# Three weight tiles of a mixer moved ahead of the transposes of its state matrices, none left in the last two units of its recurrence

## The chip, the cores and the metric

The kernel runs on one core of one Trainium2 chip. The metric is the device time in microseconds (us) of one execution. A core has a matrix engine (TensorE, PE in the profile), a vector engine (VectorE, DVE), an engine for activation functions (ScalarE, ACT), GpSimd (POOL) and SyncE (SP), which here issues the loads of all weights. The engines run side by side and wait for each other on semaphores; PE writes only to PSUM, which has eight banks. 

## The reference

The program is two stacked models on 256 tokens of width 1024. The first block (attention, linear attention, a gated recurrence and a mixture of 32 experts) is not touched. The second has two layers, each a feed-forward net, a mixer and a second feed-forward net. The mixer projects its input with one wide matrix and feeds two branches; cut to what matters here:

```python
proj = u @ w_in
z, xbc, dt_raw, u5, g_a, g_b = jnp.split(proj, SPLITS, axis=-1)
y_a = ssd_branch(z, xbc, dt_raw, ...) @ w_branch_a      # uses silu(z)
y_b = s5_branch(u5, ...) @ w_branch_b
merged = jax.nn.sigmoid(g_a) * y_a + jax.nn.sigmoid(g_b) * y_b

# s5_branch: a complex diagonal recurrence over the tokens
lam_bar = jnp.exp(lam * step)
b_bar = ((lam_bar - 1.0) / lam)[..., None] * lax.complex(b_re, b_im)
bu = jnp.einsum("blgc,gnc->blgn", ug, b_bar)
_, states = lax.associative_scan(combine, (a_elems, bu), axis=1)
y = jnp.real(jnp.einsum("blgn,gcn->blgc", states, c)) + d_skip * uf
```

The projections `z` (8 tiles of 256 columns), `g_a` and `g_b` (4 tiles each) depend on the mixer's input `u` alone, not on the recurrence.

## The kernel before

Each layer's mixer starts with the S5 branch, in this order. `u5_pe` multiplies the four tiles of `u5` into banks 0 to 3; `u5_dve` (L1759) copies them out. Then `s5_params_dve` (L1775 on) computes the recurrence's parameters with many small operations on DVE, with two visits to ACT in `s5_params_act`, scales the matrices B and C (L1831 to L1840) and raises `s5_mats`. `s5_turn_pe` waits for that, transposes the matrices in eight groups of four (L1871), one group for each of the eight PSUM banks, and DVE copies each group out (L1846, L1848) and raises `s5_mats_ready`.

The recurrence itself runs in eight units (four groups of states, two halves of the tokens). In a unit PE multiplies the inputs (`s5_in_mm`, L1898, banks 0 to 3), DVE rotates them (L1990 to L1993), scans (L2013, L2014) and rotates back (L2018 to L2021, `s5_states`), and PE multiplies the states by C (L1929, banks 4 and 5). DVE reads that result in the middle of the next unit (L1959). After units 0, 2 and 4 DVE also makes the phases of the next group (`angles`, L1967 to L1974), from which ACT makes tables (`tables`, L2039 to L2048); `tables(0)` stands ahead of unit 0, and DVE waits for it.

The sixteen tiles of `z`, `g_a` and `g_b` are called side tiles. `side_tile(n)` multiplies tile n (32 matmuls, L472) into bank 6 or 7, and ACT's `side_read(n)` applies silu (L1938, n below 8) or sigmoid (L1942) and frees the bank. Every engine follows its program order, so the place of a side tile in PE's program is written by hand: two in each unit, 2n before and 2n + 1 after the next unit's inputs, and number 15 behind the last unit's C matmuls. After number 15 comes `proj_pe`, whose weights and inputs are prepared by ACT and DVE once `y5_raw` is raised (DVE's last step of S5).

All weights go through a ring of six slots. SP loads tile T when tile T - 6 has been used, so the first two z tiles are on their way before the first u5 tile is multiplied, and the third is released by the first u5 tile.

Of the kernel before, what the change touches and what calls it, by code (L numbers as in the profile page):

```python
# [75 lines left out]
def build(nc, a, out, upto=99):  # L76
    ctx = ExitStack()
    with ctx:  # L78
# [5 lines left out]
        def sem(name):  # L84
            if name not in sems:
                sems[name] = ctx.enter_context(nc.semaphore(name))
            return sems[name]
# [59 lines left out]
        def col(t, c):  # L147
            return t[:, c:c + 1]
# [237 lines left out]
        def load_sqrt():  # L386

            nc.scalar.activation(sqrt_warm, one, ACT.Sqrt)
# [1459 lines left out]
                    ins = v.tensor_scalar(dst, bank(k, 4, P), -1.0, None, ALU.mult)  # L1848
            ins.then_inc(sem("s5_mats_ready"), 1)

        def s5_params_act(act, li):
            act.wait_ge(sem("s5_re"), li + 1)
            nc.scalar.activation(step, step, ACT.Exp).then_inc(sem("s5_step"), 1)
            act.wait_ge(sem("s5_angles"), li + 1)
            nc.scalar.activation(c_mag, c_a, ACT.Exp)
            nc.scalar.activation(c_tanh, c_a, ACT.Tanh, scale=0.5)
            nc.scalar.activation(c_half, c_th, ACT.Sin, scale=TURN / 2)
            nc.scalar.activation(c_sin, c_th, ACT.Sin, scale=TURN)
            nc.scalar.activation(c_t3, c_t3, ACT.Sin, scale=TURN)
            nc.scalar.activation(c_t4, c_t4, ACT.Sin, scale=TURN).then_inc(sem("s5_trig"), 1)  # L1860

        def s5_turn_pe(pe, li):
            pe.wait_ge(sem("s5_mats"), li + 1)
            for k in range(8):
                for q in range(4):
                    T = 4 * (k % 2) + q
                    if k < 4:
                        src = B_nat[k // 2][:, 4 * T:4 * T + 4, :].rearrange("p a b -> p (a b)")
                    else:
                        src = C_nat[k // 2 - 2][:, T, :, :].rearrange("p a b -> p (a b)")  # L1870
                    ins = nc.tensor.transpose(bank(k, 4, P)[:, q, :], src, ident[:])  # L1871
                ins.then_inc(sem("s5_turned"), 1)
# [30 lines left out]
        def side_tile(pe, li, r, n):  # L1903

            if 2 <= n < 10:
                pe.wait_ge(sem("z_read"), li * 8 + n - 1)
            elif n >= 10:
                pe.wait_ge(sem("g_read"), li * 8 + n - 9)
            feature_tile(pe, L_Z + n, r, 6 + n % 2, uT)

        def s5_pe(pe, li, r):
            pe.wait_ge(sem("s5_mats_ready"), li + 1)
            s5_in_mm(pe, li, 0)
            for n in range(UNITS):
                g, c = n // NTC, n % NTC
                side_tile(pe, li, r, 2 * n)
                if n + 1 < UNITS:

                    pe.wait_ge(sem("s5_bu_read"), li * UNITS + n + 1)
                    s5_in_mm(pe, li, n + 1)  # L1920
                    side_tile(pe, li, r, 2 * n + 1)
                pe.wait_ge(sem("s5_states"), li * UNITS + n + 1)

                parts = [work[k] for k in UNIT[n][2]]
                for q in range(2):
                    for k in range(4):
                        for o in range(4):
                            j = slice(32 * o, 32 * o + 32)
                            ins = nc.tensor.matmul(bank(4 + n % 2, 2, TC)[j, q, :], C_T[k // 2][:, 2 * g + q, j],  # L1929
                                                   parts[k][:, o, q, :], start=(k == 0), stop=(k == 3))  # L1930
                ins.then_inc(sem("s5_y"), 1)
            side_tile(pe, li, r, 15)
# [11 lines left out]
        def tile_cols(t, g):  # L1944

            return t[:, 8 * g:8 * g + 8].rearrange("p (q o) -> p o q", q=2)
# [86 lines left out]
        def s5_act(act, li, r):  # L2033
            def tables(g):
                k = g % 2
                act.wait_ge(sem("s5_phase"), li * 4 + g + 1)
                if g > 1:
                    act.wait_ge(sem("s5_states"), li * UNITS + NTC * (g - 1))
                nc.scalar.activation(cos_t[k], phase, ACT.Sin, scale=TURN / 2)  # L2039
                nc.scalar.activation(sin_t[k], phase, ACT.Sin, scale=TURN)  # L2040
                for o in range(4):
                    mag = tile_cols(c_mag, g)[:, o, :].unsqueeze(2).to_broadcast([P, 2, TC])
                    nc.scalar.activation(atab[k][:, o, :, :], mag, ACT.Copy)
                act.drain()
                nc.scalar.activation(cos_t[k], cos_t[k], ACT.Square)
                nc.scalar.activation(atab[k][:, :, :, 0:1], atab[k][:, :, :, 0:1], ACT.Copy, scale=0.0)
                act.drain()
                nc.scalar.activation(cos_t[k], cos_t[k], ACT.Copy, bias=1.0, scale=-2.0).then_inc(  # L2048
                    sem("s5_tables"), 1)

            tables(0)
            for n in range(15):
                if n % 4 == 2 and n < 12:
                    tables(n // 4 + 1)
                side_read(act, li, r, n)


# [430 lines left out]
        @block.scalar  # L2488
        def _(act):
            mod_act(act)  # L2490
            pre_norm_act(act, 0)
            win1_act(act)
            lam_act(act)
            attention_act(act)
            gla_act(act)
            lru_act(act)
            if upto >= 2:
                pre_norm_act(act, 1)
                router_act(act)
                extra = experts_act(act)  # L2500
            if upto >= 3:
                with act.Fori(0, LAYERS) as li:
                    r = li * ROUNDS + extra

                    def gains(name):
                        return lambda k: col(vec2, V2[name] + k)
                    ffn_first_upper(act, L_FFN1, r)
                    load_sqrt()
                    rms_act(act, li * 3 + 2)
                    act.wait_ge(sem("vec2_ready"), li + 1)  # L2510
                    ffn_act(act, L_FFN1, r, li * 2, li * 3 + 2, gains("ffn1_pre_g"), lambda: layer_start_act(act, li))
                    load_sqrt()
                    act.wait_ge(sem("tile_mm"), (li * 2 + 1) * NT + 1)
                    post_norm_act(act, True, li * 3)
                    rms_act(act, li * 3 + 3)
                    mix_u_act(act, li * 3 + 3, gains("mix_pre_g"))
                    s5_params_act(act, li)
                    s5_act(act, li, r)
                    proj_act(act, li, r)
                    ssd_act(act, li, r)  # L2520
                    load_sqrt()
                    split_done(act, li, S_WOUT + 3)
                    post_norm_act(act, False, li * 3 + 1)
                    rms_act(act, li * 3 + 4)
                    ffn_act(act, L_FFN2, r, li * 2 + 1, li * 3 + 4, gains("ffn2_pre_g"))
                    load_sqrt()
                    act.wait_ge(sem("tile_mm"), (li * 2 + 2) * NT + 1)
                    post_norm_act(act, True, li * 3 + 2)
# [49 lines left out]
        @block.tensor  # L2578
        def _(pe):
            mod_pe(pe)  # L2580
            pre_norm_pe(pe, 0)
            win1_pe(pe)
            qk_norm_pe(pe)
            attention_pe(pe)
            oa_mean_pe(pe)
            gla_pe(pe)
            lru_pe(pe)
            wout1_pe(pe)
            if upto >= 2:
                pre_norm_pe(pe, 1)  # L2590
                router_pe(pe)
                extra = experts_pe(pe)
            if upto >= 3:
                with pe.Fori(0, LAYERS) as li:
                    r = li * ROUNDS + extra
                    layer_start_pe(pe, li)
                    rms_pe(pe, li * 3 + 2)
                    ffn_pe(pe, L_FFN1, r, li * 2)
                    rms_pe(pe, li * 3 + 3)
                    u5_pe(pe, li, r)  # L2600
                    s5_turn_pe(pe, li)
                    s5_pe(pe, li, r)
                    proj_pe(pe, li, r)
                    ssd_pe(pe, li, r)
                    rms_pe(pe, li * 3 + 4)
                    ffn_pe(pe, L_FFN2, r, li * 2 + 1)
                    for n in range(NPAD):
                        landed(pe, L_PAD + n, r)

                        multiplied(pe, L_PAD + n - 1, r)  # L2610
                        pe.sem_inc(w_used, 1)
# [18 lines left out]
```

## Time and profile before

| | us |
|---|---|
| median of 3 runs | 3273.64 |
| lowest and highest run | 3269.78 and 3276.14 |
| the profiled execution | 3273.41 |
| its span, first to last instruction | 3271.8 |
| PE busy in the span | 2931.7 (90%) |
| DVE busy | 1353.5 (41%) |
| ACT busy | 928.4 (28%) |

Busy times are averages over stages with different limits. The mixers of the two layers begin at about 1630 and 2555 us of the span. The profile's mean granted clock of PE is 0.946 of full speed.

### The profile page before, as it was taken

How to read it: one execution, taken by the hardware profiler on the slowest of the kernel's cores; microseconds unless marked ns; L12 is line 12 of the kernel's file. 1: busy time of each engine (PE TensorE's matmuls, PEld its weight loads, DVE VectorE, ACT ScalarE, POOL GpSimd, SP SyncE). 2: the span in 40 equal slices, each digit the busy share in tenths (PEclk: the TensorE clock that was granted, in tenths of full speed). 3: DMA queues.
4: the chain of work that ended last, by engine and by line, in shares of the span. 5: the costliest groups of instructions: out<-in, count | busy, mean ns of one | idle time of the engine just before them, and what ended most of it. 6: DMA issues, size and time to landing. Idle time of an engine off the chain costs nothing. (4 is left out here: it accounts for less than half of the span.)

```text
span 3271.8 us, 45833 instructions
## 1 busy us (share of the span) xinstructions
PE 2931.7 (90%) x18157; PEld 2152.5 (66%) x18157; DVE 1353.5 (41%) x1818; ACT 928.4 (28%) x1160; POOL 67.6 (2%) x130
## 2 busy tenths in 40 slices
PE   8853699999999999989979999899799699999898
PEld 4742544333333333369868898889799587988798
DVE  0144311111111111144459865454454499746544
ACT  0013011111111111144312346344443122554443
POOL 3000100000000000010000000000000000000000
PEclk9875799999999999999989999999899899999899
DMA  9440299999999999995423443455476233534452
GB/s 333 148 154 1 62 367 417 418 418 418 417 419 418 417 418 418 418 315 187 148 67 115 129 129 108 159 178 183 133 214 183 71 91 104 168 103 155 149 186 83
DMA packets 343175, 737.69 MB, mean 225 GB/s; under 512 B 14200, under 2 KB 259504, under 8 KB 308224
## 3 DMA queue, kind: packets, MB, share of 16 engines
q1 hardware_dynamic: 338272, 726.71, 60.9%
q0 software_dynamic: 4768, 9.12, 1.2%
q8 instruction: 92, 1.51, 0.2%
q14 instruction: 43, 0.35, 0.0%
HBM read 734.73 MB, written 1.05 MB: 225 GB/s over the span
## 5 line engine op out<-in xcount | busy, mean ns | idle before, releaser
L472 PE MATMUL ps<-arena,ring 128*128 128x256 f32 x2304 | 521.9, 387 | 3.8 <-DVE arena L376 3.8
L1326 PE MATMUL ps<-u_upper,w_lower 128*128 128x256 f32 x1984 | 523.7, 284 | 0.2
L472 PEld LDWEIGHTS ps<-arena,ring 128*128 128x128 f32 x2304 | 442.1, 194 | 69.8 <-issue 4.3
L1326 PE MATMUL ps<-u_upper,w_upper 128*128 128x256 f32 x1408 | 401.2, 285 | 3.2 <-DVE u_lower L1720 3.2
L1326 PE MATMUL ps<-u_lower,w_upper 128*128 128x256 f32 x1408 | 400.1, 284 | 0.0
L1714 DVE TENSOR_TENSOR w_lower<-ring,w_upper 128x2048 fp32r<-128x2048 f32 x128 | 293.3, 2291 | 216.0 <-ACT w_upper L1679 216.0
L1363 PE MATMUL ps<-arena 128*64 128x512 f32 x1632 | 365.5, 599 | 14.0 <-DMA arena<-in_exp_w_up 14.0
L1326 PEld LDWEIGHTS ps<-u_upper,w_lower 128*128 128x128 f32 x1984 | 368.5, 193 | 1.0 <-DVEq L2165 1.0
L1478 DVE TENSOR_SCALAR arena<-ps 128x512 f32<-128x512 f32 x34 | 23.5, 691 | 790.6 <-PE ps L1363 790.6
L1679 ACT ACTIVATE w_upper<-ring 128x2048 fp32r<-128x2048 f32 x128 | 244.7, 1912 | 195.8 <-PE ps L1326 195.7
L1363 PEld LDWEIGHTS ps<-arena 128*64 128x64 f32 x1632 | 110.2, 137 | 252.0 <-issue 198.2
L1326 PEld LDWEIGHTS ps<-u_upper,w_upper 128*128 128x128 f32 x1408 | 271.9, 193 | 6.2 <-DVE u_lower L1720 4.6
L1326 PEld LDWEIGHTS ps<-u_lower,w_upper 128*128 128x128 f32 x1408 | 271.9, 193 | 1.4
L1372 PE MATMUL ps<-ring,arena 128*64 128x512 f32 x1088 | 241.0, 595 | 0.0
L1326 PE MATMUL ps<-w_upper,hidden_parts 128*128 128x512 f32 x704 | 218.2, 391 | 3.3 <-DVE w_lower L1714 3.3
L1372 PEld LDWEIGHTS ps<-ring,arena 128*64 128x64 f32 x1088 | 75.1, 137 | 161.7 <-issue 161.7
L1439 ACT ACTIVATE arena<-arena 128x512 f32<-128x512 f32 x34 | 21.5, 631 | 489.6 <-DVE arena L1478 489.6
L1363 PE MATMUL ps<-ring,arena 128*64 128x512 f32 x544 | 129.8, 602 | 29.4 <-DMA ring<-in_exp_w_up 29.4
L1326 PEld LDWEIGHTS ps<-w_upper,hidden_parts 128*128 128x128 f32 x704 | 129.3, 188 | 29.6 <-issue 4.9
L1326 PE MATMUL ps<-w_lower,hidden_parts 128*128 128x512 f32 x352 | 137.0, 389 | 0.0
L1354 PE MATMUL ps<-arena 128*128 128x64 f32 x1120 | 132.3, 278 | 0.0
L1354 PEld LDWEIGHTS ps<-arena 128*128 128x128 f32 x1120 | 131.1, 196 | 1.5 <-issue 1.5
(583 smaller groups left out, 3678.1 us busy)
## 6 DMA issues: line engine op xcount, KB each, us to landing
arena<-in_exp_w_up SPq DMA_DIRECT2D x204, 1024.0 KB, 20.2
ring<-in_exp_w_down SPq DMA_DIRECT2D x136, 1024.0 KB, 22.3
ring<-in_w_in SPq DMA_DIRECT2D x75, 1024.0 KB, 5.8
ring<-in_exp_w_up SPq DMA_DIRECT2D x68, 1024.0 KB, 24.1
ring<-in_ffn_w_gate SPq DMA_DIRECT2D x44, 1024.0 KB, 5.7
ring<-in_ffn_w_up SPq DMA_DIRECT2D x44, 1024.0 KB, 5.4
ring<-in_ffn_w_down SPq DMA_DIRECT2D x44, 1024.0 KB, 4.9
ring<-in_ada_w SPq DMA_DIRECT2D x24, 1024.0 KB, 11.8
```

What stands on the lines that cost most here:

```text
L472: ins = nc.tensor.matmul(bank(b, 2, TOK)[:, m, :], w[:, k, m * P:(m + 1) * P], rhs[:, k, :], start=(k == 0 and (part is None or (part == 0 ...
L1326: ins = nc.tensor.matmul(out_, w_ if w_is_lhs else x_, x_ if w_is_lhs else w_, start=start and n == 0, stop=stop and n == 2, skip_group_ch ...
L1354: ins = nc.tensor.matmul(bank(B_PICK, KT, BT)[:, k, :], xn[:, t, k * P:(k + 1) * P], sel[:, t, :], start=(t == 0), stop=(t == TT - 1))
L1363: ins = nc.tensor.matmul(ps[BT * h:BT * h + BT, b, :], xe[:, k, :], w[:, cs], start=False, stop=(k == KT - 1), skip_group_check=True)
L1372: ins = nc.tensor.matmul(ps[BT * h:BT * h + BT, B_PICK, :], hidden_t[:, c, j, :], w[:, j, HALF * h:HALF * h + HALF], start=(c == 0 and j = ...
L1439: nc.scalar.activation(X_sig, X_gate, ACT.Sigmoid, scale=1.702).then_inc(sem("expert_sigmoid"), 1)
L1478: v.tensor_scalar(X_gate, bank(B_GATE, HALF), 7.0, None, ALU.min).then_inc(sem("expert_gate"), 1)
L1679: nc.scalar.activation(WH[idx % 3], ring[:, T % SLOTS, :], ACT.Copy).then_inc(sem("tile_upper"), 1)
L1714: v.tensor_tensor(WL[idx % 3], ring[:, T % SLOTS, :], WH[idx % 3].bitcast(F32), ALU.subtract).then_inc(w_used, 1)
```

## The change

Side tiles 0, 1 and 2 are multiplied at the start of `s5_turn_pe`, before PE waits for the matrices, and ACT reads them at the end of `s5_params_act`. As two of the transposes' banks are those of the side tiles, PE waits before the transposes for ACT's third read. The tiles 3 to 14 stand two in each of units 0 to 5; units 6 and 7 have none; number 15 stays behind the last unit. ACT's `tables(1)`, `tables(2)` and `tables(3)` stand before its reads 5, 9 and 13, in place of 2, 6 and 10, so they keep their units.

```diff
-        def s5_params_act(act, li):
+        def s5_params_act(act, li, r):
...
             nc.scalar.activation(c_t4, c_t4, ACT.Sin, scale=TURN).then_inc(sem("s5_trig"), 1)
-
-        def s5_turn_pe(pe, li):
+            for n in range(EARLY):
+                side_read(act, li, r, n)
+
+        EARLY = 3
+
+        def s5_turn_pe(pe, li, r):
+            for n in range(EARLY):
+                side_tile(pe, li, r, n)
             pe.wait_ge(sem("s5_mats"), li + 1)
+            pe.wait_ge(sem("z_read"), li * 8 + EARLY)
...
                 g, c = n // NTC, n % NTC
-                side_tile(pe, li, r, 2 * n)
+                if n < 6:
+                    side_tile(pe, li, r, EARLY + 2 * n)
                 if n + 1 < UNITS:
 
                     pe.wait_ge(sem("s5_bu_read"), li * UNITS + n + 1)
                     s5_in_mm(pe, li, n + 1)
-                    side_tile(pe, li, r, 2 * n + 1)
+                    if n < 6:
+                        side_tile(pe, li, r, EARLY + 2 * n + 1)
...
             tables(0)
-            for n in range(15):
-                if n % 4 == 2 and n < 12:
-                    tables(n // 4 + 1)
+            for n in range(EARLY, 15):
+                if n in (5, 9, 13):
+                    tables(n // 4)
                 side_read(act, li, r, n)
```

## Rows read from the trace of the kernel before

**Rows 1.** Stretches: length, busy PE, PEld, DVE, ACT, POOL, granted clock, DMA, GB/s
```profile
1661.97:1681.48 19.51, 0.00 (x0) 0.00 (x0) 15.13 (x42) 2.45 (x8) 0.00 (x0) 0.58 0.17 54
...
1688.44:1846.99 158.55, 145.27 (x1185) 125.52 (x1185) 148.82 (x174) 35.88 (x55) 0.00 (x0) 0.96 0.33 100
...
2586.70:2606.22 19.52, 0.00 (x1) 0.00 (x1) 15.14 (x42) 2.45 (x8) 0.00 (x0) 0.59 0.20 54
```

**Rows 2.** DVE's waits from 1688.44 to 1846.99: total, times, longest (us)
```profile
DVE arena L1990 <- ACT arena L2048: 5.6, 1, 5.6
DVE arena L1990 <- issue: 0.7, 3, 0.2
```

**Rows 3.** PE's longest group of waits from 1688.44 to 1858.99
```profile
PE ps L1929 <- DVE arena L2021: 9.5, 4, 7.0
```

**Rows 4.** Timeline of PE, first layer: start, us, instruction, [idle before <-releaser]
```profile
1633.97 28.00 PE L472 MATMUL ps<-arena,ring 128*128 128x256 f32 x128
1681.49 5.69 PE L1871 MATMUL ps<-ident,arena 128*128 128x128 f32 x32 [19.52 <-DVE arena L1840]
...
1832.85 7.17 PE L472 MATMUL ps<-arena,ring 128*128 128x256 f32 x32
...
1846.99 3.64 PE L1929 MATMUL ps<-arena 128*32 128x128 f32 x64 [6.96 <-DVE arena L2021]
1850.56 8.28 PE L472 MATMUL ps<-arena,ring 128*128 128x256 f32 x32
```

**Rows 5.** Timeline of DVE, first layer
```profile
1655.09 0.69 DVE L1759 COPY arena<-ps 128x512 f32<-128x512 f32 x1 [6.21 <-PE ps L472]
1662.00 0.69 DVE L1759 COPY arena<-ps 128x512 f32<-128x512 f32 x1 [6.22 <-PE ps L472]
...
1680.21 1.22 DVE L1840 TENSOR_TENSOR arena<-arena 128x1024 f32<-128x1024 f32 x1
1682.64 0.69 DVE L1846 COPY arena<-ps 128x512 f32<-128x512 f32 x1 [1.21 <-PE ps L1871]
...
1687.11 1.28 DVE L1848 TENSOR_SCALAR arena<-ps 128x512 f32<-128x512 f32 x2
1688.30 1.42 DVE L1967 TENSOR_TENSOR arena<-arena,iota_t 128x256 f32<-128x256 f32 x4
...
1829.35 1.23 DVE L1990 TENSOR_TENSOR arena<-ps,arena 128x1024 f32<-128x1024 f32 x1
...
1855.66 2.28 DVE L2162 TENSOR_TENSOR w_lower<-ring,w_lower 128x2048 fp32r<-128x2048 f32 x1
```

**Rows 6.** Timeline of ACT, first layer
```profile
1668.10 0.21 ACT L1860 ACTIVATE arena<-arena 128x32 f32<-128x32 f32 x1
...
1794.50 1.28 ACT L2039 ACT_TABLE_LOAD   x1 [1.28 <-DVE arena L1974]
...
1840.06 0.60 ACT L1942 ACTIVATE arena<-ps 128x512 f32<-128x512 f32 x1 [8.39 <-PE ps L472]
```

**Rows 7.** The page's DMA issues: KB each, us to landing
```profile
ring<-in_w_in SPq DMA_DIRECT2D x75, 1024.0 KB, 5.8
```

**Rows 8.** Timeline of PE: eight transposes at full clock, later in the layer
```profile
1948.71 1.09 PE L2230 MATMUL ps<-ident,arena 128*128 128x128 f32 x8
```

**Rows 9.** All transposes of that line: ns shortest/median/longest, first and last start
```profile
L2230 PE MATMUL ps<-ident,arena x64: 272/273/331, 1948.7 to 2880.3; 128*128 128x128 f32 x64
```

**Rows 10.** Busy time and granted clock (third from the end) in short stretches
```profile
1840.00:1842.60 2.60, 0.03 (x1) 0.00 (x0) 2.53 (x4) 0.60 (x1) 0.00 (x0) 1.00 0.42 90
...
1843.00:1844.00 1.00, 0.00 (x0) 0.00 (x0) 1.00 (x2) 0.00 (x0) 0.00 (x0) 0.50 1.05 353
...
1852.60:1853.60 1.00, 1.00 (x6) 0.84 (x5) 0.15 (x1) 1.00 (x2) 0.00 (x0) 0.89 0.00 0
...
1681.50:1684.00 2.50, 2.50 (x12) 2.50 (x13) 1.20 (x2) 0.00 (x0) 0.00 (x0) 0.50 0.00 0
...
1686.00:1687.20 1.20, 1.17 (x11) 0.94 (x9) 1.20 (x3) 0.00 (x0) 0.00 (x0) 1.00 0.00 0
```

More of the change, by code:

```diff
@@ L2516, in _ @@
                     mix_u_act(act, li * 3 + 3, gains("mix_pre_g"))
-                    s5_params_act(act, li)
+                    s5_params_act(act, li, r)
                     s5_act(act, li, r)
@@ L2600, in _ @@
                     u5_pe(pe, li, r)
-                    s5_turn_pe(pe, li)
+                    s5_turn_pe(pe, li, r)
                     s5_pe(pe, li, r)
```

## The prediction, made before the changed kernel was run

> **What bounds the kernel now.** The changed code runs once in each of two layers, so I left the averages of the page aside (PE is busy 90% of the whole span, DVE 41%) and read the stage itself. First the busy time of its stretches [rows 1]. In the first, from the end of the last u5 tile to the transposes, PE does nothing for 19.51 us while DVE is busy for 15.13 us; the second layer has the same stretch, 19.52 us. That is the hole that the change fills. In the second, the recurrence, PE is busy 145.27 us of 158.55 and DVE 148.82 us. Busy shares that near to each other don't say which engine sets the length, so I read the waits inside it next. DVE waits once for ACT, 5.6 us for the first tables, and else 0.7 us in three pieces for nothing that the profile shows; it never waits for PE [rows 2]. PE waits for DVE, 9.5 us in four pieces for the states alone [rows 3]. The last of them, 6.96 us, stands before the last unit's C matmuls [rows 4]: PE had done its fifteenth tile (number 14) at 1840.02 us, 1832.85 + 7.17, and DVE was still in a unit that it began at 1829.35 [rows 5]. So **DVE sets the length of the recurrence**, and before it the chain is u5 copies, parameters, matrices, transposes, copies of the transposes, phases, tables; only two pieces of it are PE's: the transposes, and the C matmuls behind the last unit. Third, the timelines around both ends of the stage [rows 4 to 6] give the sizes.
>
> **The change part by part**, per layer.
>
> *The three tiles leave the loop.* They take 3 x 7.17 = 21.5 us of PE work out of units that DVE sets [rows 2 to 4]. Worth nothing: in every unit PE would wait longer for the same states. Cover: DVE's own work. If that cover were gone, it would be worth up to the whole 21.5 us (rival 1).
>
> *The three tiles ahead of the transposes.* The u5 tiles follow each other every 1662.00 - 1655.09 = 6.91 us [rows 5] (the copies start as the tiles end), and these three have the same shape and follow at once. The last u5 tile ends at 1633.97 + 28.00 = 1661.97, so the third side tile ends at 1661.97 + 3 x 6.91 = 1682.70. Their weights are there: a tile lands 5.8 us after its issue [rows 7], and the third was released by the first u5 tile, some 21 us before. The bank waits are harmless: tile 2 needs read 0, which stands on ACT behind the last trigonometric step (1668.10 + 0.21) [rows 6], and tile 0 ends at 1668.88, tile 2 begins at 1675.79; a table load of 1.28 us and a read of 0.60 [rows 6] fit between. DVE's waits on ACT in the parameters (for the step and for the trigonometric values) are served before any read, so nothing is queued ahead of them.
>
> *The new wait.* The transposes wait for ACT's read of tile 2: it starts 0.04 us after the tile's end (1840.06 against 1840.02) and takes 0.60 [rows 4, 6], and PE follows DVE's last step by 1681.49 - (1680.21 + 1.22) = 0.06 us [rows 4, 5], which I take for ACT too. So the transposes start at 1682.70 + 0.04 + 0.60 + 0.06 = 1683.40 in place of 1681.49: **1.91 us later**. Behind that wait stands the whole of PE's program, and DVE waits for the first transposes at once. The part of the change that fills the hole overfills it by 1.2 us, and the read adds 0.7.
>
> *The transposes at full clock.* Today they begin at the low level, 1.2 GHz (granted 0.50), to which the clock had fallen some 3 us after PE's last matmul (the mean of 0.58 over 19.51 us), and reach 2.4 GHz only near their end [rows 1, 10]. In the changed kernel PE stops for 0.7 us only and should still have 2.4 GHz. Then four transposes take 1.09 us less four spacings of (1.09 - 0.27)/7 = 0.117, about 0.62, where 0.27 is the length of one [rows 8, 9], and DVE's first copy starts 0.62 + 0.05 = 0.67 us after PE's start in place of 1682.64 - 1681.49 = 1.15 [rows 4, 5]: 0.48 back. From there eight copies took 1688.30 - 1682.64 = 5.66 us, the first few held back by PE. Without PE in the way they go at DVE's pace: the last two at 0.60 (1.19 for both), the rest I put at 0.64, between that and the full duration of 0.69: 6 x 0.64 + 1.19 = 5.03, so 0.63 back [rows 5]. Together **1.11 back**. The bounds are none of it, if the clock were low in spite of the tiles, and all of it; I take all, because after the tile that ended at 1840.02 the clock stayed full for all of 2.6 us without a matmul [rows 10].
>
> *Sum at the start of the loop:* 1.91 - 1.11 = 0.80 us later, and phases, tables and all units follow unchanged.
>
> *ACT.* Read 8 is now the first sigmoid and comes before `tables(2)`, so ACT switches functions once more each way, 2 x 1.28 = 2.6 us. It waited over 8 us for PE before its reads [rows 6], and the tables are wanted a unit later. The load ahead of the first silu moves into the hole. No cost. SP issues the same loads in the same order, three tiles earlier; a ring slot is never short here, as these tiles take longer (6.91 us) than their loads (5.8) [rows 5, 7]. POOL's queue is not touched.
>
> *Units 6 and 7 without tiles.* PE has only 32 input matmuls and 64 C matmuls in each, and waits in between. The clock then falls: after tile 14 it did so today, within 3 us of its end [rows 4, 10]. A rule against the change stands here too: the Trainium skill (TensorE: Matmul & The Clock Gate, "Why this matters for your kernels") warns of idle gaps over about 3 us between bursts; the trace agrees in kind, with 0.50 by 1843 us. But the last C matmuls start cold today already: 3.64 us, and tile 15 then takes 8.28 in place of 7.17 [rows 4]; full clock is back at about 1852.8 [rows 10], 5.8 us after their start. The matmuls of units 6 and 7 before that may double, from some 2 or 3 us each, inside units of over 17 us of DVE [rows 4, 5]. So I put the end at nothing. Bounds: against the 5.8 us of today, the return took under 4.5 us in the transposes, where the clock was up before 1686.00 [rows 4, 10], and I allow 2 us later than today as well; half of the difference is PE time: from 0.7 less to 1.0 more. PE is what counts there: tile 15 ends at 1858.84, and the split weights of the first projection tile are ready at 1857.94 [rows 4, 5], so at most 0.9 could be won.
>
> *Total:* 2 x 0.80 = 1.6 us on the profiled execution's 3273.41: 3275.0. That execution is 0.23 us under the median of the three runs, so about **3275.1** as a median.
>
> **The rivals.**
>
> 1. *The loop is bound by PE.* PE was busy 92% of it [rows 1] and stands between DVE and ACT everywhere. Then three tiles less are worth 3 x 7.17 - 1.91 = 19.6 us a layer, 39.2 in all: 3234. Against it: DVE has no wait on PE in the loop [rows 2]. I give it 4%.
>
> 2. *No rebate from the clock*: the transposes stay slow and the whole 1.91 counts: 3273.4 + 3.8 = 3277.2, with late warming at the end, 2 x 1.0, up to 3279.2. For it: today a good 2.5 us of transposes run at 0.50 with PE fully busy [rows 10]. 18%. The Trainium skill (TensorE: Matmul & The Clock Gate, "PE-mode transpose") says that transposes do not bring the full clock, as they don't count as activity; by that the sum would come nearer to this rival's than to mine. The row of 1686.00 shows 1.00 with only transposes since 1681.49, so this trace disagrees with it.
>
> 3. *Slower: the low clock lasts through tile 15.* With PE nearly idle for two units, the return to 2.4 GHz could come later than today's 5.8 us after the last unit's states. At 1.2 GHz tile 15 would take up to 2 x 7.17 = 14.3 us in place of 8.28, 6.1 a layer on PE's path to the first projection tile: 3275.0 + 12.1 = 3287. It decides from a return 4.9 us later than today on (half of that, twice, and 1.6 make 6.5 us). Against it: after 19.5 us without any matmul the clock returned within 4.5 us [rows 4, 10], so a long rest before does not delay it. 7%.
>
> 4. *The change doesn't do what it says*: the tiles wait for their weights or for ACT, and the transposes start much later. Every us is two in the total. Against it the slack of 15 us in the load of the third tile. 2%, a few us slower, within 0.2%.
>
> **How the numbers follow.** A measurement of this kernel can tell about 0.2%, 6.5 us, from no change. My forecast, 3275, has 62%; rival 2 has 18%, rival 4 2%, rival 1 4%, rival 3 7%; the 7% that is left is for what I don't see, 2 faster, 2 within the bound, 3 slower. Faster: 4 + 2 = 6%. Same: 62 + 18 + 2 + 2 = 84%. Slower: 7 + 3 = 10%. The range: the lowest of the mechanism is 3273.4 + 2 x (0.80 - 0.7) = 3273.6, the highest that of rival 2, 3279.2; the three runs lie up to 3.9 us under and 2.5 over their median. So 3269.5 to 3281.5; it leaves out rivals 1 and 3 and what I don't see.
>
> **What would show it.** Right: the stretch before the transposes has about 20.7 us of PE work and the transposes start about 1.9 us later after the last u5 copy (21.4 us in place of 19.5); the eight copies behind them take 5.0 us in place of 5.7; DVE's time from its first L1967 to its last L2021 is unchanged within 0.3 us; PE's waits for L2021 grow by some 20 us a layer; the clock is 0.50 through most of units 6 and 7, and tile 15 takes 8 to 9 us. Wrong: DVE's loop is shorter (rival 1), which would mean that its waits on PE hid in something other than idle time; the clock at the transposes is 0.50 (rival 2); tile 15 takes over 10 us (rival 3); or a stage that the change doesn't touch moves by more than these few us.

## The result, and the profile after

| | before | after |
|---|---|---|
| median of 22 runs of each (us) | 3275.31 | 3279.61 |
| ratio of after to before | | 1.0014, 95% interval 1.0008 to 1.0021 |
| span of the profiled execution (us) | 3271.8 | 3274.7 |

By the ratio the change makes the kernel slower by 4.6 us, 2.6 to 6.9 by the interval; the medians differ by 4.3. One run of the kernel before, 3460.34 us, was a slow one, and the ratio leaves it out. The 4.6 us are inside the 0.2% (6.5 us) that was forecast as "the same", and the median is inside the range, but the step is three times the 1.6 us of the sum. A second comparison gave 3.6 us (run after_again, below).

The hole is filled. PE's timeline of the changed kernel in the first layer (start, us, instruction, idle before and its releaser), and DVE's (the last u5 copy, the copies of the transposes, the first phase) against [rows 4, 5]:

```profile
1682.65 3.71 PE L1878 MATMUL ps<-ident,arena 128*128 128x128 f32 x32 [0.69 <-ACT arena L1947]
1688.27 4.71 PE L1905 MATMUL ps<-arena 32*128 32x128 f32 x32 [1.91 <-DVE arena L1848]
...
1846.88 3.64 PE L1938 MATMUL ps<-arena 128*32 128x128 f32 x64 [14.40 <-DVE arena L2030]
1850.45 8.22 PE L472 MATMUL ps<-arena,ring 128*128 128x256 f32 x32
```

```profile
1661.28 0.69 DVE L1759 COPY arena<-ps 128x512 f32<-128x512 f32 x1 [6.21 <-PE ps L472]
...
1683.34 3.68 DVE L1846 COPY arena<-ps 128x512 f32<-128x512 f32 x6 [2.60 <-PE ps L1878]
1686.94 1.28 DVE L1848 TENSOR_SCALAR arena<-ps 128x512 f32<-128x512 f32 x2
1688.13 1.42 DVE L1976 TENSOR_TENSOR arena<-arena,iota_t 128x256 f32<-128x256 f32 x4
```

PE waits no longer for the matrices but for ACT's read, and DVE waits 2.60 us for the first transposes in place of 1.21. The waits of the changed kernel's loop, first DVE's from 1688.2 to 1846 us, then PE's from 1688.2 to 1861, against [rows 2, 3]:

```profile
DVE arena L1999 <- ACT arena L2057: 5.6, 1, 5.6
DVE arena L1999 <- issue: 0.7, 3, 0.2
```

```profile
PE ps L1938 <- DVE arena L2030: 28.6, 6, 14.4
PE ps L1905 <- DVE arena L2002: 3.4, 2, 2.9
```

DVE's waits are the same to the tenth, and PE's for the states have grown by 19.1 us (28.6 - 9.5): the tiles taken out of the loop became waiting time of PE. The stretches of the changed kernel's first layer with busy PE, PEld, DVE, ACT and POOL, then the granted clock, DMA share and GB/s:

```profile
1661.30:1682.60 21.30, 20.66 (x96) 17.85 (x94) 15.14 (x42) 5.52 (x12) 0.00 (x0) 1.00 0.48 148
1682.60:1686.40 3.80, 3.71 (x32) 3.48 (x32) 3.06 (x6) 0.00 (x0) 0.00 (x0) 1.00 0.81 229
...
1688.00:1694.80 6.80, 6.53 (x37) 5.95 (x38) 3.47 (x7) 3.14 (x6) 0.00 (x0) 0.56 0.00 0
...
1834.80:1851.90 17.10, 5.02 (x68) 4.16 (x69) 12.47 (x17) 0.50 (x1) 0.00 (x0) 0.52 0.00 1
```

The transposes run at 2.4 GHz (1.00) throughout, where they had 1.2 GHz for their first 4 us [rows 10]. The clock falls behind them instead, at 1688.8, under the first input matmuls (4.71 us, 2.82 in the kernel before), where DVE has other work.

**Where the time went.** I compared the two traces stage by stage, from the last u5 copy of each layer (L1759). "S5" ends at the first projection matmul, "dt" at SSD's first DVE copy, "rest" at the first update of x (L413); the three make "mixer". The last column runs from the first layer's last u5 copy to the last update of x in the second layer (L413) and so leaves out the first block, whose length differs by some us from execution to execution. All in us, first and second layer:

| kernel | S5 | dt | rest | mixer | to the end |
|---|---|---|---|---|---|
| before | 196.95, 197.16 | 89.93, 89.92 | 190.30, 190.34 | 477.17, 477.43 | 1604.07 |
| after | 197.51, 197.41 | 89.94, 91.61 | 190.25, 191.59 | 477.70, 480.61 | 1607.75 |

Of the 3.7 us, 0.8 are S5's in both layers together, which is where the change is. The other 2.9 us are in the second layer behind S5, in code that was not touched: 1.7 in the dt stage and 1.3 behind it, where another 3.4 us at 1.2 GHz begin 293.5 us after the u5 copy. The kernel before has none at that place. PE's timeline at the first of the two shows the dt projection (32 narrow matmuls, 32 columns each) and the two tiles behind it, first of the kernel before, then of the changed one:

```profile
2853.10 3.91 PE L2080 MATMUL ps<-arena 128*128 128x32 f32 x32
2856.82 15.50 PE L472 MATMUL ps<-arena,ring 128*128 128x256 f32 x64
```

```profile
2853.11 4.12 PE L2089 MATMUL ps<-arena 128*128 128x32 f32 x32
2857.04 16.97 PE L472 MATMUL ps<-arena,ring 128*128 128x256 f32 x64
```

The same 64 matmuls take 1.5 us longer, and the stretch around their start shows why (kernel before, then changed; columns as above):

```profile
2855.60:2859.00 3.40, 3.40 (x16) 3.04 (x16) 1.60 (x5) 1.79 (x3) 0.00 (x0) 0.61 0.00 0
2859.00:2862.20 3.20, 3.20 (x14) 2.74 (x14) 0.45 (x2) 3.11 (x5) 0.00 (x0) 0.88 0.00 0
```

```profile
2855.40:2862.20 6.80, 6.80 (x25) 5.81 (x25) 2.33 (x7) 4.90 (x7) 0.00 (x0) 0.55 0.00 0
```

PE is busy all the time in both. The clock steps down near the end of the dt matmuls, for 3.4 us in the kernel before and for 6.8 us in the changed one. So the experiments have three theories to tell apart. **Theory 1**: the change costs the delay of DVE's chain, and the rest is chance. **Theory 2**: the last unit's C matmuls often had the full clock in the kernel before, and never now. **Theory 3**: the clock's steps come at moments that the kernel doesn't set, and a small shift of PE's work against them decides how much of it runs at 1.2 GHz.

### The profile page after: what moved, and what is told of

Same layout as the page of the kernel before. It is cut to its first block and busy times, and to the rows that moved or that the text cites. A ratio compares the mean times of both kernels' runs of the same rounds, so it can differ in the third digit from the quotient of the medians.

```text
span 3274.7 us, 45837 instructions
## 1 busy us (share of the span) xinstructions
PE 2937.7 (90%) x18157; PEld 2156.7 (66%) x18157; DVE 1353.6 (41%) x1818; ACT 933.6 (29%) x1164; POOL 67.8 (2%) x130
## 5 line engine op out<-in xcount | busy, mean ns | idle before, releaser
L1363 PE MATMUL ps<-ring,arena 128*64 128x512 f32 x544 | 129.8, 602 | 28.8 <-DMA ring<-in_exp_w_up 28.6
```

The source lines that it names most:

```text
L1363: ins = nc.tensor.matmul(ps[BT * h:BT * h + BT, b, :], xe[:, k, :], w[:, cs], start=False, stop=(k == KT - 1), skip_group_check=True)
```

## The experiments

Ratios are to the kernel before on the same chip, with 95% intervals. The stage times of all runs stand in a table behind them.

**before_again and after_again**: the two kernels once more, no edit.

> The kernel before once more, for a second sample of its granted clock. Measured unit in all these runs: the S5 stage, from the last copy of a u5 tile (L1759) to the first matmul of the projection (L1326), 196.95 and 197.16 us in the two layers of the kernel before. Theory 1 (only the delay of DVE's chain, some 0.4 to 0.6 us a layer, is the change's; the rest of the measured 4.6 us is where PE's clock happens to step in later stages): the stage is 197.0 +- 0.3 here too, with the last unit's C matmuls at the low clock (3.64 us) and tile 15 at 8.3; ratio 1.000. Theory 2 (the 7 us rest before the last unit's states is short enough that in many executions of the kernel before the clock is still up there, while in the changed one it never is): in this sample at least one layer has the C matmuls at 1.95 us and tile 15 at 7.2, and the stage is up to 2.7 us shorter.

> The changed kernel once more, beside the kernel before on the same chip. Theory 1: ratio 1.0003 to 1.0014, S5 stage 0.2 to 0.6 us longer than before in each layer, transposes 1.9 us later after the last u5 copy. Theory 2: ratio 1.0014, the C matmuls of the last unit at 3.6 us in both layers, as always in this kernel.

Measured: before_again 1.0002 (0.9993 to 1.0011), after_again 1.0011 (1.0002 to 1.0020), 3.6 us. after_again repeats the changed kernel almost to the tenth: the first layer is 477.59 and the second again 480.61, so the 2.9 us are no chance of one execution. before_again has one layer as before and one in which the clock was back sooner behind the last states: S5 195.89 in place of 197.16. Theory 2's condition is met there only in part: behind the same wait (6.97 us, 6.96 in the kernel before) the C matmuls began at the low clock too, but took 3.15 us in place of 3.64, and tile 15 7.17 in place of 8.34. Of the 2.4 us that this mixer is shorter, 1.8 are given back behind it, and the sum is 1603.53 against 1604.07.

**late_wait**: the changed kernel; the wait for ACT's third read stands only before the two transpose groups whose banks need it.

```diff
-            pe.wait_ge(sem("z_read"), li * 8 + EARLY)
             for k in range(8):
+                if k == 6:
+                    pe.wait_ge(sem("z_read"), li * 8 + EARLY)
```

> The changed kernel with the wait for ACT's third read moved from before all transposes to before those into banks 6 and 7. It takes away the read's 0.7 us and leaves the tiles' 1.2 us. The transposes start 0.69 us earlier than in the changed kernel; DVE's copies are the slower party behind them, so the S5 stage should be 0.6 to 0.7 us shorter a layer than the changed kernel's (ratio to the kernel before 1.0000 to 1.0010 by theory 1). If the transposes' start is not what sets DVE's chain, the stage stays as long as in the changed kernel.

Measured: 0.9987 (0.9978 to 0.9996), 4.3 us faster than the kernel before, and a median 7.9 us below after_again's on the same chip. The phases start 25.95 us after the last u5 copy, 0.91 earlier than in the changed kernel. That is 1.8 us in two layers, and 7.9 were won. The S5 stage itself is 1.9 us shorter a layer, where 0.6 to 0.7 were expected. The timelines of this run, at the end of S5 and behind the dt matmuls:

```profile
1851.29 3.33 PE L1939 MATMUL ps<-arena 128*32 128x128 f32 x64 [14.18 <-DVE arena L2031]
1854.55 7.17 PE L472 MATMUL ps<-arena,ring 128*128 128x256 f32 x32
...
2853.08 3.66 PE L2090 MATMUL ps<-arena 128*128 128x32 f32 x32
2856.58 14.06 PE L472 MATMUL ps<-arena,ring 128*128 128x256 f32 x64
```

Tile 15 has the full clock (7.17 in place of 8.22), since it came back 2.9 us after the states and not 5.8, and the two tiles behind dt have it too (14.06 in place of 16.97). Theory 1 can't give this.

**tile15_first**: the kernel before, with tile 15 in the wait for the last states.

```diff
                     side_tile(pe, li, r, 2 * n + 1)
+                else:
+                    side_tile(pe, li, r, 15)
                 pe.wait_ge(sem("s5_states"), li * UNITS + n + 1)
...
                 ins.then_inc(sem("s5_y"), 1)
-            side_tile(pe, li, r, 15)
```

> The kernel before with one edit at the other end: side tile 15 is multiplied ahead of the last unit's C matmuls, in the 7 us in which PE waits for the last states, instead of behind them. By the price of the low clock and of the tile, PE has 7.1 us of work in a 7.0 us wait: C matmuls at full clock (1.95 in place of 3.64), DVE's last read 1.6 us earlier, and the first projection tile then waits for its split weights instead of for tile 15, at 1858.95 - 2.6. S5 stage 2.3 to 2.7 us shorter a layer than before, total 4.6 to 5.4 us faster, ratio 0.9984 to 0.9986. If the end of the loop is not PE's (rival 3's chain does not hold), the stage is unchanged.

Measured: 0.9998 (0.9989 to 1.0007). The stage gave what was forecast, 194.68 and 194.72 us, 2.3 and 2.4 less:

```profile
1832.74 14.08 PE L472 MATMUL ps<-arena,ring 128*128 128x256 f32 x64
1846.89 1.95 PE L1931 MATMUL ps<-arena 128*32 128x128 f32 x64
```

But the sum is 1603.76 against 1604.07. The mixers end 2.1 and 2.2 us earlier, and the time from there to the next layer's u5 copy grows from 447.56 to 449.77 us, the last stretch of the second layer from 201.91 to 203.74. Both begin with the second feed-forward net. The stretch there, kernel before and then this run:

```profile
2135.00:2150.00 15.00, 7.07 (x44) 6.48 (x43) 10.15 (x17) 9.78 (x20) 7.30 (x14) 0.77 0.31 103
```

```profile
2135.00:2150.00 15.00, 8.60 (x40) 8.19 (x41) 10.40 (x17) 11.06 (x20) 7.76 (x14) 0.54 0.22 47
```

The net starts earlier and spends what it won at 1.2 GHz: the low stretch there lasts 13.7 us in place of 6.8. My expectation (0.9984 to 0.9986) had named no such loss; it was theory 1's, and it missed.

**before_plus2 and before_plus1**: the kernel before, PE's program untouched, with a delay of DVE's chain between the copies of the transposes and the phases (two pairs of a small operation and a drain, and one pair).

```diff
             ins.then_inc(sem("s5_mats_ready"), 1)
+            for _ in range(2):
+                v.tensor_scalar(c_t1, c_t1, 1.0, None, ALU.mult)
+                dve.drain()
```

> The kernel before with two small DVE operations and their drains (a multiplication by 1.0 of 32 columns nobody reads later) between the copies of the transposes and the phases: by such operations' spacing in the trace 0.26 us each, some 0.5 us a layer, which is what the changed kernel's DVE chain is late by (0.56 and 0.43). PE's program is untouched. Theory 1 (a delay of the chain costs its own length): 1.0 us in all, ratio 1.0003. Theory 3 (PE's clock changes at moments that the kernel does not set; a delay of 0.5 us moves stretches of low clock in later stages, and costs or wins up to 3.4 us a layer): the same picture as in the changed kernel, low clock for 6.8 us in place of 3.4 after the dt matmuls of the second layer, 3.5 to 4.5 us in all, ratio 1.0011 to 1.0014.

> The kernel before with one small DVE operation and its drain, 0.26 us a layer, where before_plus2 had two (0.5 us a layer cost 8.3 us in all). Theory 1: 0.5 us in all, ratio 1.0002. Theory 3: a step, not a line: in each layer either as the kernel before (the dip behind the dt matmuls at 3.4 us, mixer 477.2 to 477.5 us) or as before_plus2 (6.8 us and a further one at 293, mixer 480.5), so 0 to 7 us in all.

Measured: before_plus2 1.0026 (1.0015 to 1.0037), 8.3 us; before_plus1 1.0006 (0.9997 to 1.0015). This rules theory 1 out. Theory 3 had the direction and the place, but only 3.5 to 4.5 us, as it put the longer dip in one layer. DVE's timeline of before_plus2 has the delay, 0.50 us:

```profile
1687.31 1.28 DVE L1848 TENSOR_SCALAR arena<-ps 128x512 f32<-128x512 f32 x2
1688.50 0.43 DVE L1851 TENSOR_SCALAR arena<-arena 128x32 f32<-128x32 f32 x2
1689.00 1.43 DVE L1970 TENSOR_TENSOR arena<-arena,iota_t 128x256 f32<-128x256 f32 x4
```

and PE's, at the dt matmuls and behind them, is the changed kernel's:

```profile
2856.99 4.16 PE L2083 MATMUL ps<-arena 128*128 128x32 f32 x32
2860.96 16.93 PE L472 MATMUL ps<-arena,ring 128*128 128x256 f32 x64
```

S5 is 0.3 us longer a layer, and the mixers 3.2 us, in both layers here (480.42 and 480.68). With one pair (before_plus1) the mixers are 477.59 and 477.49. So the price is a step, not a line, and it needs none of the change's own edits, only a delay. But the length of the delay alone doesn't set it: before_plus1's S5 stages (197.39 and 197.34) are as long as before_plus2's (197.27 and 197.52).

**late_wait_plus4**: late_wait with four such pairs.

> The kernel of run late_wait with four such DVE operations in the same place, some 1.0 us a layer, which gives back a little more than the 0.91 us that its chain had won on the changed kernel's. Theory 1: 2.1 us slower than late_wait, which measured 4.3 us faster than the kernel before (ratio 0.9987), so 0.9993. Theory 3: all of late_wait's gain goes, and it is as the changed kernel or a little worse, ratio 1.0010 to 1.0020, with the full clock back about 5.8 us after the last unit's states in place of 3.0.

Measured: 1.0018 (1.0009 to 1.0027), which is 0.31% or some 10 us above late_wait's ratio, for a delay of 1.0 us a layer: the gain goes, as theory 3 had it. The S5 stage alone is 2.0 and 2.1 us longer than late_wait's. Its 11 runs lie between 3274.8 and 3284.5 us, a wider spread than that of any other of these variants, and its profiled execution (3275.0, one of the two lowest; mixers 477.18 and 477.42) is not typical of them. Its layers have no dip at the dt matmuls, and the clock was back 4.9 and 5.1 us after the last states, not the 5.8 of the expectation. Which steps the slower ones had, no trace shows.

**after_warm and after_warm24**: the changed kernel with matmuls that nobody reads in unit 7, to keep PE busy up to the last C matmuls (48 of them, then 24).

```diff
                         side_tile(pe, li, r, EARLY + 2 * n + 1)
+                else:
+                    pe.wait_ge(sem("g_read"), li * 8 + 7)
+                    for k in range(48):
+                        nc.tensor.matmul(bank(6, 2, TOK)[:, 0, :], ident[:], uT[:, k % KT, :], start=True, stop=True)
                 pe.wait_ge(sem("s5_states"), li * UNITS + n + 1)
```

> The changed kernel with 48 matmuls (ident by uT, into bank 6, which nobody reads again there) in unit 7, ahead of the last unit's C matmuls, to keep PE busy in its rest of 14 us. Direct effect: the C matmuls take 1.95 us in place of 3.64 and tile 15 7.2 in place of 8.2, so the first projection matmul comes 2.3 us earlier a layer (the stage 195.1 in place of 197.45). Theory 1: 4.6 us faster than the changed kernel, ratio to before 0.9997 or so. Theory 3: the S5 stage gets its 2.3 us, but part of it is given back in low clock later on, and the sum is not forecast by the stage; as in tile15_first, whose S5 stage was 2.4 us shorter a layer and whose total was that of the kernel before.

> Run after_warm with half of the added matmuls, since its 48 took 20.99 us and kept the last unit's C matmuls waiting 4.8 us past the states. 24 take some 10.5 to 13 us of the rest of 14.4. C matmuls at full clock (1.95 us) right behind the states, tile 15 in 7.2 us, S5 stage 195.1 us in both layers, 2.3 less than in the changed kernel. Theory 1: 4.6 us faster than the changed kernel, which was 3.6 over the kernel before on this measure: ratio 0.9997. Theory 3: the stage gets its 2.3 us, the total is not forecast by it.

Measured: after_warm 1.0023 (1.0014 to 1.0032), after_warm24 1.0013 (1.0004 to 1.0022). Both missed, by their sizes. The 48 took 20.99 us (96 instructions, see the last section) and held the C matmuls up until 6.5 us past the states (the 4.8 in the second expectation is too small; S5 201.5). The 24 took 10.63 and ended 3.9 us too early:

```profile
1835.50 10.63 PE L1934 MATMUL ps<-arena,ident 128*128 128x256 f32 x48
1850.04 3.64 PE L1942 MATMUL ps<-arena 128*32 128x128 f32 x64 [3.91 <-DVE arena L2034]
```

The clock had fallen again by 1850.04 (the C matmuls took 3.64 us), and after_warm24 is the changed kernel to within 0.2 us in every stage (1607.60). It shows one thing: 10.63 us of work for PE in unit 7 that ended 3.9 us before the states was worth nothing. What a full clock at the last C matmuls would be worth in the changed kernel was not measured.

**after_short_dt**: the changed kernel with one of the eight contraction steps of the dt projection; seven eighths of that product are left out.

```diff
-                for k in range(KT):
+                for k in range(1):
```

> The changed kernel with only the first of the eight contraction steps of the dt projection (L2089), which leaves out seven eighths of that product. Direct effect: 3.2 us less of narrow matmuls a layer. If the burst of narrow matmuls is what the low clock behind it comes from, the stretches of low clock at 269 us after the last u5 copy (3.4 us in the first layer, 6.8 in the second) vanish, and from the first projection matmul to the first copy of the SSD stage it takes 89.9 - 3.2 - 1.7 = 85.0 and 91.6 - 3.2 - 3.4 = 85.0 us, the same in both layers. If it is another cause, 86.7 and 88.4 us.

Measured: 0.9983 (0.9974 to 0.9992). The dt stage takes 85.14 us in both layers, where 85.0 was expected if the narrow matmuls bring the low clock, and 86.7 and 88.4 if not:

```profile
2850.08 0.53 PE L2089 MATMUL ps<-arena 128*128 128x32 f32 x4
2850.45 14.06 PE L472 MATMUL ps<-arena,ring 128*128 128x256 f32 x64
```

The two tiles have the full clock in both layers. So the low clock at that place needs the burst of 32 narrow matmuls, in which PE counts as busy throughout. It is not enough: late_wait has the same burst (3.66 us) and no dip. A dip of 3.4 us some 287 us after the u5 copy is in both layers here (rest 191.5); in the changed kernel the first layer had none there.

**early2**: two tiles ahead of the transposes.

```diff
-        EARLY = 3
+        EARLY = 2
...
-                if n < 6:
+                if n < 7:
                     side_tile(pe, li, r, EARLY + 2 * n)
...
-                if n in (5, 9, 13):
+                if n in (4, 8, 12):
                     tables(n // 4)
```

> The changed kernel with two tiles ahead of the transposes in place of three (number 14 moves into unit 6, the read wait is for two). The tiles end 5.7 us before the matrices are ready, so the transposes start as in the kernel before, 19.5 us after the last u5 copy; the clock will have fallen again by then or fall during them, so DVE's copies take about as long as before. S5 stage 196.3 to 197.0 us. Theory 1: ratio 0.9996 to 1.0000. Theory 3: as the kernel before within 0.1%, with the side of it set by where the states fall (184.9 us after the copy in the kernel before, from which the clock came back 5.8 us later in three of four layers and 2.6 us later in one).

Measured: 1.0003 (0.9994 to 1.0012), S5 197.22 and 197.26: as the kernel before, 0.2 us past the expected stage. Filling the hole only as far as it goes was worth nothing: the transposes start 19.59 us after the last u5 copy, 19.48 in the kernel before.

**both_ends**: late_wait with the tiles late in the loop and number 15 ahead of the last C matmuls.

```diff
-                if n < 6:
-                    side_tile(pe, li, r, EARLY + 2 * n)
+                if n >= 2:
+                    side_tile(pe, li, r, 2 * n)
...
-                    if n < 6:
-                        side_tile(pe, li, r, EARLY + 2 * n + 1)
+                    if n >= 1:
+                        side_tile(pe, li, r, 2 * n + 1)
+                else:
+                    side_tile(pe, li, r, 15)
...
-            side_tile(pe, li, r, 15)
...
-                if n in (5, 9, 13):
-                    tables(n // 4)
+                if n in (3, 6, 10):
+                    tables((n + 2) // 4)
```

> The kernel of run late_wait with the remaining tiles moved towards the end of the loop: unit 0 has none, unit 1 only number 3, units 2 to 7 two each, and number 15 stands ahead of the last unit's C matmuls. The states are ready as in late_wait (184.6 us after the last u5 copy), the C matmuls run at full clock, and the first projection matmul comes 1.3 us earlier than in late_wait, 194.2 us after the copy. Theory 1: 2.6 us faster than late_wait, ratio 0.9979. Theory 3: anything from that to none of it.

Measured: 0.9990 (0.9981 to 0.9999). S5 is 194.20 us in both layers, as forecast, 1.4 and 1.3 less than late_wait's, and to the end it takes 3.0 us more than late_wait (1600.54 against 1597.55). late_wait has the lowest ratio of those that compute everything (0.9987); the intervals of the two overlap, so that one is faster than the other is not shown.

All stage times, as in the table above:

| kernel | S5 | dt | mixer | to the end | ratio |
|---|---|---|---|---|---|
| before_again | 197.00, 195.89 | 89.93, 88.26 | 477.21, 475.00 | 1603.53 | 1.0002 |
| tile15_first | 194.68, 194.72 | 89.66, 89.74 | 475.03, 475.23 | 1603.76 | 0.9998 |
| before_plus1 | 197.39, 197.34 | 89.93, 89.93 | 477.59, 477.49 | 1604.52 | 1.0006 |
| before_plus2 | 197.27, 197.52 | 91.62, 91.62 | 480.42, 480.68 | 1610.65 | 1.0026 |
| after_again | 197.44, 197.41 | 89.93, 91.61 | 477.59, 480.61 | 1607.59 | 1.0011 |
| after_warm | 201.58, 201.49 | 88.25, 88.25 | 481.10, 480.93 | 1611.46 | 1.0023 |
| after_warm24 | 197.45, 197.41 | 89.93, 91.62 | 477.59, 480.59 | 1607.60 | 1.0013 |
| after_short_dt | 197.45, 197.41 | 85.14, 85.14 | 474.09, 474.02 | 1597.63 | 0.9983 |
| late_wait | 195.59, 195.52 | 88.25, 88.26 | 474.00, 473.89 | 1597.55 | 0.9987 |
| late_wait_plus4 | 197.62, 197.66 | 88.26, 88.25 | 477.18, 477.42 | 1604.04 | 1.0018 |
| early2 | 197.22, 197.26 | 89.93, 89.93 | 477.48, 477.50 | 1604.37 | 1.0003 |
| both_ends | 194.20, 194.20 | 89.96, 89.78 | 474.30, 474.75 | 1600.54 | 0.9990 |

**What goes with the step in the traces.** The two layers of the changed kernel, each cut at the first dt matmul, at the fall of the clock and at its return (columns as above):

```profile
1928.01:1931.12 3.11, 3.11 (x31) 3.11 (x29) 1.74 (x4) 2.06 (x4) 0.00 (x0) 1.00 0.01 3
1931.12:1934.53 3.41, 3.41 (x11) 2.91 (x11) 1.10 (x3) 2.35 (x5) 0.00 (x0) 0.50 0.00 0
...
2853.11:2856.13 3.02, 3.02 (x30) 3.02 (x29) 1.69 (x4) 2.06 (x4) 0.00 (x0) 1.00 0.01 3
2856.13:2862.96 6.83, 6.83 (x20) 5.66 (x20) 1.59 (x6) 5.23 (x7) 0.00 (x0) 0.50 0.01 1
```

The fourteen traces of this document have 26 layers with the full burst of 32. In 15 of them the clock fell during the burst. It stayed down for 3.4 us in the ten in which it fell 3.04 to 3.24 us after the first of these matmuls, and for 6.8 us in the five in which it fell 2.87 to 3.03 us after it. In the other 11 it did not fall there at all. Whether it falls doesn't follow the length of S5: apart from after_warm, late_wait_plus4 has the longest S5 stages, and no fall. That is a relation read from traces. No run moved the fall against the burst on purpose. Nor does any show theory 3's words "moments that the kernel doesn't set": in all 15 layers the fall comes 269.3 to 269.8 us after the last u5 copy.

## Why the prediction was right, and where its sum was too small

- **DVE sets the loop: right.** From the first phase to the last rotation it took 157.47 us, 157.42 before. Rival 1 is out.
- **The transposes start 1.91 us later: right.** They start 1682.65 - 1661.28 = 21.37 us after the last u5 copy against 19.49, 1.88 later, of which 0.69 is the wait for ACT.
- **The rebate of the clock: right, and mis-sized by little.** The first copy starts 0.69 us after the first transpose (0.67 forecast), the eight copies take 4.79 us (5.03 forecast). The phases come 0.56 us later in the first layer and 0.42 in the second, where 0.80 stood: the rebate was 1.3 and 1.5 us, not 1.11. Rival 2 is out, and so is rival 4: the three tiles took 20.66 us, without a wait for weights that shows.
- **The end of the loop costs nothing: right for the direct part.** C matmuls 3.64 us as before, tile 15 8.22 against 8.28. Rival 3 did not occur: late in the loop the clock was at 0.50 in two long stretches, and it was back 5.8 and 5.6 us after the last states (5.9 and 6.0 before). The S5 stages together are 0.8 us longer.
- **"Two times 0.80 is the total": wrong, and this is the step that failed.** The sum carried the delay of S5 unchanged through everything behind it, and gave the dt and SSD stages no term of their own. The traces show 2.9 us more in the second layer's dt and SSD stages. The skeleton of rival 3, PE at 1.2 GHz for longer behind S5, was what happened, but in a place I had not looked at and by 2.9 us, not 12. I had named a stage that the change doesn't touch as a sign of error, and it was. That the result is inside the range all the same is in part luck: by its own bounds the sum reaches 3273.4 + 2 x (0.80 + 1.0) = 3277.0, and the median is 3279.61. The room above that stood there for rival 2, which did not occur, and for the spread of the runs (added up, it makes 3269.7 to 3281.7, not 3269.5 to 3281.5). Of the 4.5 us between 3275.1 and 3279.6, 1.7 are the kernel before, whose median is 3275.31 over 22 runs where the three runs at hand had 3273.64.
- **Theory 2** is not needed for that: one layer of four of the kernel before had the clock back sooner, and it saved 0.5 us in the end.

That a delay of the size of the change's, alone, makes the same stages longer is shown (before_plus2), that one pair in place of two did not (before_plus1), and that taking 0.91 us a layer off takes 7.9 us off (late_wait). It is shown too that the dip at the dt matmuls needs them (after_short_dt). The first layer of the changed kernel escapes the longer dip although its S5 stage (197.51 and 197.44 in two executions) is no shorter than the second's (197.41). What differs is how long after the first dt matmul the clock fell: 3.11 and 3.05 us in the first layer, 3.02 and 3.03 in the second. That this decides is argued from the traces and not shown by an edit, and what decides whether the clock falls there at all stays open.

## What to carry to other kernels

Before moving work into an engine's idle time, ask who waits for that engine next: here the hole in PE was in DVE's chain, three tiles overfilled it by 1.2 us, and a wait for a bank, placed before all the transposes in place of before the two groups that need it, added 0.7. The same tiles with the wait where the bank is needed are 4.3 us faster than the kernel before. Where PE is the bound and its granted clock steps up and down several times behind the edit, forecast the stage, and give the total a margin of some us either way: here gains of 2.3 us a layer vanished, and a delay of 0.5 us a layer cost 4. Choose between versions by the total, and judge a mechanism by the stage.

## What the runs showed of the hardware

- PE's clock fell while PE was busy without a pause, 2.9 to 3.2 us into a burst of 32 matmuls of 128x32, for 3.4 or 6.8 us (15 layers of 26). In the other 11 the burst took 3.65 to 3.66 us and the clock stayed up, as it did with 4 matmuls in place of 32.
- In the kernel before the clock rose to 1.00 with nothing but fp32 transposes on PE since 1681.49 [rows 10]. In the changed one it fell at 1688.8, 2.4 us after 3.71 us of them, of which PE rested 1.91 us (the input matmuls then took 4.71 us in place of 2.82).
- After the last states the clock came back after 2.6 to 2.9 us (late_wait, one layer of before_again) or after 4.9 to 6.0 us (before, after, before_plus1, before_plus2, late_wait_plus4, early2, after_warm24). The moment of the states doesn't choose alone: they were ready 185.1 us after the u5 copy in the layer of before_again and in the second layer of before, and the clock was back 2.6 and 6.0 us later.
- An fp32 matmul of the program stands as two instructions in these rows (a transpose as one), and one with 256 columns takes 0.44 us at full clock (48 in 20.99 us, 96 instructions). Counts of matmuls in this document are counts of instructions, except those of the code of after_warm and after_warm24.
